# Modulation chunks behind projection tiles, a grouped mLSTM projection, and cross logits one head ahead

### Which function is being tuned?

```python
h = _rmsnorm(x, g_mix[l])
z = h @ w_in[l]
...
y_sb = _merge_heads(_stick_breaking(...))                     # 8 heads of 128
hm = _mlstm(...)                                              # 4 heads of 256
hm = _rmsnorm(hm, ml_norm_g[l].reshape(ML_HEADS, 1, ML_HD))
y_ml = (_merge_heads(hm) * jax.nn.sigmoid(ml_o.astype(jnp.float32))).astype(dt)
kv = _rmsnorm(mem, g_mem[l]) @ w_mem_kv[l]
mem_k, mem_v = jnp.split(kv, 2, axis=-1)
y_x = _merge_heads(_cross_attention(...))                     # 4 heads of 256, 256 memory rows
gates = jax.nn.sigmoid(gate_pre + b_gate[l]).reshape(bsz, seq, N_BRANCH, D_MODEL)
mixed = (gates[:, :, 0] * (y_sb @ w_sb_proj[l])
         + gates[:, :, 1] * (y_ml @ w_ml_proj[l])
         + gates[:, :, 2] * (y_x @ w_x_proj[l]))
x = x + mixed @ w_out[l]
...
mod = (c_act @ w_mod[l] + b_mod[l])[:, None]                  # second block: 1024 -> 6144
```

### What does the change do?

The projections wait for the features of one k tile at a time (`ready`). Modulation steps 12 to 15 move from the gap ahead of the mLSTM projection behind its tiles 4 to 7, in the stream too. The first four tiles of that projection run as a group, k tile by k tile, with the turn of the last head in their midst. The cross logits of a head are computed during the head before, two token tiles to a bank. The memory norm adds all its squares on DVE, and one split of ScalarE stands ahead of the copies of the normed memory.

```diff
-    def tile_unit(q, name, b, hi, lo, cols=S):
+    def tile_unit(q, name, b, hi, lo, cols=S, ready=None):
...
         for k in range(KT):
             w = slice(k * P, (k + 1) * P)
+            if ready:
+                q.wait_ge(*ready(k))
...
-    def group_unit(q, names, hi, lo, ready, cols=S, first=GROUP_FIRST):
+    def group_unit(q, names, hi, lo, ready, cols=S, first=GROUP_FIRST, beside={}):
...
-        for k, i in order:
+        for n, (k, i) in enumerate(order):
+            if n in beside:
+                beside[n](q)
...
+    def sb_proj_pe(q):
         for u in range(KT):
-            tile_unit(q, (name, u), slot_bank(name, u), hi, lo)
+            tile_unit(q, ("sb_proj", u), slot_bank("sb_proj", u), sb_yhi, sb_ylo, ready=lambda k: sb_dve.at("ylo", k))
...
-    def ml_turn_bank(c):
-        return 3 * c
+    def ml_turn_bank(h, c):
+        return 4 + c if h == ML_HEADS - 1 else 3 * c
...
-    def ml_out_pe(q):
-        mod_units(q, 12, 2)
-        mod_units(q, 13, 1)
-        ml_turn_pe(q, ML_HEADS - 1)
-        mod_turn(q, 12, 2)
-        mod_units(q, 14, 2)
-        mod_turn(q, 13, 1)
-        mod_units(q, 15, 1)
-        mod_turn(q, 14, 2)
-        mod_turn(q, 15, 1)
+    GROUP_OF_THREE = [(k, i) for k in range(3) for i in range(3)] + [(k, 3) for k in range(3)]
+
+    def ml_proj_pe(q):
+
+        group_unit(q, [("ml_proj", i) for i in range(4)], mhi, mlo, lambda k: ml_dve.at("ylo", k // 2, k % 2), first=GROUP_OF_THREE,
+                   beside={10: lambda q: ml_turn_pe(q, ML_HEADS - 1)})
+        for u in range(4, KT):
+            tile_unit(q, ("ml_proj", u), slot_bank("ml_proj", u), mhi, mlo)
+            mod_units(q, 8 + u, 6 + u % 2)
 
     def ml_out_act(q):
-        split_high(q, 4)
+        split_high(q)
         ml_high(q, ML_HEADS - 1)
-        split_high(q, 4)
...
-    norm_mem = Norm("mem", mem, M, 196)
+    norm_mem = Norm("mem", mem, M, 196, last=KT - 1)
...
+                if half and n == 3:
+                    x_logits_pe(q, 0)
                 rows_unit(q, ("memv", half, n), 2 * half, MT, memhi, memlo, 2 * n, 512)
...
-                split_high(q)
+                if (h, k) != (3, 0):
+                    split_high(q)
...
                 elif h == 2:
+                    split_high(q)
                     for t in range(KT):
                         norm_mem.high(q, t, memhi)
...
+    def x_logits_pe(q, h):
+
         q.wait_ge(*x_act.at("q", 2 * h + 1))
         q.wait_ge(*x_dve.at("k scaled", h))
-        for tt in range(TT):
-            q.wait_ge(*emptied(4 + tt))
-            fill(4 + tt, "x logits", h, tt)
-            for k in range(2):
-                i = e.matmul(bank[4 + tt][:, 0:M], xq[:, 2 * h + k, tt * P:(tt + 1) * P], xk[:, 2 * h + k, :], start=(k == 0), stop=(k == 1))
-            i.then_inc(*x_pe.up("logits", h, tt))
+        for n in range(2):
+            q.wait_ge(*emptied(4 + n))
+            fill(4 + n, "x logits", h, n)
+            for t in range(2):
+                tok = slice((2 * n + t) * P, (2 * n + t + 1) * P)
+                for k in range(2):
+                    i = q.e.matmul(bank[4 + n][:, t * M:(t + 1) * M], xq[:, 2 * h + k, tok], xk[:, 2 * h + k, :], start=(t == k == 0), stop=(k == 1),
+                                   skip_group_check=True)
+            i.then_inc(*x_pe.up("logits", h, n))
...
+        if h + 1 < X_HEADS:
+            x_logits_pe(q, h + 1)
         mod_turn(q, 20 + h, 2)
         tile_unit(q, ("gate2", 2 * h + 1), 1, hhi, hlo)
...
-        gated_act(q, "ml_proj", mgate, 8, ml_sig)
+        gated_act(q, "ml_proj", mgate, 8, ml_sig, chunks=(1, 2, 1, 0, 3, 3, 3, 2))
         x_in_act(q)
+        x_exp_act(q, 0)
...
-    for j in range(12, 16):
-        rows(("mod", j), "w_mod", j * 256, 256)
     for u in range(KT):
         tile(("ml_proj", u), "w_ml_proj", u * P)
+        if u >= 4:
+            rows(("mod", 8 + u), "w_mod", (8 + u) * 256, 256)
```

More of the change, by code:

```diff
@@ L288, in rows_unit, with __init__ @@
         i.then_inc(*used.up(*name))
-    LAST_ADDED = KT - 3
     NORM_COLS = {"mix": 164, "mem": 168, "ctx": 172, "mlp": 176, "tokens": 180, "ffn": 232, "final": 236}
     class Norm:
-        def __init__(self, name, src, n, at, bufs=2, sums=7, spread=7, preload=True):
-            self.preload = preload
+        def __init__(self, name, src, n, at, bufs=2, sums=7, spread=7, preload=True, last=KT - 3):
+            self.preload, self.last = preload, last
             self.name, self.src, self.n, self.bank, self.bufs, self.to, self.toks = name, src, n, sums, bufs, spread, n // P
@@ L317, in add @@
         def add(self, q, k):
-            if 1 <= k <= LAST_ADDED:
+            if 1 <= k <= self.last:
                 q.wait_ge(*norm_act.at(self.name, "sq", k))
@@ L328, in total @@
             fill(self.bank, self.name, "sum")
-            for k in range(LAST_ADDED, KT):
-                q.wait_ge(*(norm_dve.at(self.name, "sum", k) if k == LAST_ADDED else norm_act.at(self.name, "sq", k)))
-                src = self.acc if k == LAST_ADDED else self.sq[k % self.bufs]
+            for k in range(self.last, KT):
+                q.wait_ge(*(norm_dve.at(self.name, "sum", k) if k == self.last else norm_act.at(self.name, "sq", k)))
+                src = self.acc if k == self.last else self.sq[k % self.bufs]
                 for tt in range(self.toks):
                     i = q.e.matmul(bank[self.bank][:, tt:tt + 1], src[:, tt * P:(tt + 1) * P], ones[:, 0:1],
-                                   start=(k == LAST_ADDED and tt == 0), stop=(k == KT - 1), skip_group_check=True)
+                                   start=(k == self.last and tt == 0), stop=(k == KT - 1), skip_group_check=True)
             i.then_inc(*norm_pe.up(self.name, "total"))
@@ L607, in program, with gated_act @@
     prod = place("prod", 188.5, [P, S])
-    def gated_pe(q, name, hi, lo, ready):
-        q.wait_ge(*ready)
+    def sb_proj_pe(q):
         for u in range(KT):
-            tile_unit(q, (name, u), slot_bank(name, u), hi, lo)
-    def gated_act(q, name, gate_raw, bias_at, sigs, beside=None):
+            tile_unit(q, ("sb_proj", u), slot_bank("sb_proj", u), sb_yhi, sb_ylo, ready=lambda k: sb_dve.at("ylo", k))
+    def gated_act(q, name, gate_raw, bias_at, sigs, beside=None, chunks=KT * (1,)):
         for u in range(KT):
@@ L618, in gated_act @@
             q.e.activation(sigs[u % 2][:], gate_raw[:, u, :], ACT.Sigmoid, bias=col("b_gate", bias_at + u)).then_inc(*gate_act.up(name, u))
-            split_high(q)
+            split_high(q, chunks[u])
             if beside and u:
@@ L788, in ml_head_pe @@
         mod_turn(q, 8 + h, 2)
-    def ml_turn_bank(c):
-        return 3 * c
+    def ml_turn_bank(h, c):
+        return 4 + c if h == ML_HEADS - 1 else 3 * c
     def ml_turn_pe(q, h):
         for c in range(2):
-            b = ml_turn_bank(c)
+            b = ml_turn_bank(h, c)
             q.wait_ge(*ml_dve.at("normed", h, TT - 1))
@@ L885, in ml_rows @@
         for c in range(2):
-            u, b = 2 * h + c, ml_turn_bank(c)
+            u, b = 2 * h + c, ml_turn_bank(h, c)
             q.wait_ge(*ml_pe.at("turned", h, c))
@@ L901, in ml_low, with ml_proj_beside_dve @@
             q.e.tensor_tensor(mlo[:, u, :], rows[:, u, :], mhi[:, u, :].bitcast(F32), ALU.subtract).then_inc(*ml_dve.up("ylo", h, c))
-    def ml_out_pe(q):
-        mod_units(q, 12, 2)
-        mod_units(q, 13, 1)
-        ml_turn_pe(q, ML_HEADS - 1)
-        mod_turn(q, 12, 2)
-        mod_units(q, 14, 2)
-        mod_turn(q, 13, 1)
-        mod_units(q, 15, 1)
-        mod_turn(q, 14, 2)
-        mod_turn(q, 15, 1)
+    GROUP_OF_THREE = [(k, i) for k in range(3) for i in range(3)] + [(k, 3) for k in range(3)]
[5 more added lines that the diff above has]
+            mod_units(q, 8 + u, 6 + u % 2)
     def ml_out_act(q):
-        split_high(q, 4)
+        split_high(q)
         ml_high(q, ML_HEADS - 1)
-        split_high(q, 4)
     def ml_out_dve(q):
         ml_normalise(q, ML_HEADS - 1)
-        mod_copy(q, 12, 2)
         ml_rows(q, ML_HEADS - 1)
-        mod_add(q, 12, 2)
-        mod_copy(q, 13, 1)
         ml_low(q, ML_HEADS - 1)
[L926 to L930, removed]
+    def ml_proj_beside_dve(q, u):
+        if u >= 4:
+            mod_copy(q, 8 + u, 6 + u % 2)
     mem = place("x_mem", 104, [P, KT, M])
@@ L959, in x_in_pe @@
             tile_unit(q, ("xq", 2 * h), x_query_bank(h, 0), hhi, hlo)
+            if h == 0:
+                mod_turn(q, 15, 7)
             if h:
@@ L979, in x_in_pe @@
                     q.wait_ge(*x_act.at("k squared", h))
-                    q.wait_ge(*emptied(4))
-                    fill(4, "x k norms", h)
+                    q.wait_ge(*emptied(6))
+                    fill(6, "x k norms", h)
                     for k in range(2):
-                        i = q.e.matmul(bank[4][:, 0:M], ones[:], xsqk[:, k, :], start=(k == 0), stop=(k == 1))
```

(56 more changed lines are left out.)

### What does the profiler show before the change?

The page is one execution under the profiler, slowest core; times in us unless marked ns, Lnnn a source line. Parts: engine busy times, 40 slices in busy tenths (PEclk is TensorE's granted clock), DMA queues, the critical chain, the costliest instruction groups (busy, mean ns, idle before and its releaser), DMA issues.

```text
span 2214.7 us, 23929 instructions
## 1 busy us (share of the span) xinstructions
PE 2133.3 (96%) x10030; PEld 1724.3 (78%) x10030; DVE 765.9 (35%) x1117; ACT 850.4 (38%) x1273; POOL 845.1 (38%) x351
## 2 busy tenths in 40 slices
PE   6999999999989999999999999997999998999998
PEld 5887777887767877888888886775888886888886
DVE  3002111861522233633012116778422235533202
ACT  4235553644633434434224223345423223333221
POOL 3432224542132723435444442432344442544441
PEclk9999999999999999999999999998999999999998
DMA  4322323231243523333333322231233331333331
GB/s 157 106 76 77 114 78 128 91 99 63 105 152 143 171 95 137 120 96 105 105 95 95 95 77 99 87 113 64 77 97 100 98 95 48 114 95 97 103 96 47
DMA packets 60545, 222.16 MB, mean 100 GB/s; under 512 B 6836, under 2 KB 7348, under 8 KB 60054
## 3 DMA queue, kind: packets, MB, share of 16 engines
q1 hardware_dynamic: 60438, 220.64, 30.5%
HBM read 218.51 MB, written 2.10 MB: 100 GB/s over the span
## 4 chain that ended last, share of the span: by engine, by line
PE 90%; DVE 6%; ACT 2%; issue 1%; DMA 1%; POOL 0%; DVEq 0%; ACTq 0%
PE bank L246 17%; PE bank L247 17%; PE bank L248 17%; PE bank L1285 4%; PE bank L1286 4%; PE bank L1287 4%; PE bank L267 2%; PE bank L285 2%; PE bank L287 2%; PE bank L286 2%; PE bank L268 2%; PE bank L269 2%; PE bank L543 2%; PE bank L333 1%; PE bank L418 1%; PE bank L771 1%
## 5 line engine op out<-in xcount | busy, mean ns | idle before, releaser
L226 POOL TENSOR_TENSOR wlo<-raw,whi 128x1024 fp32r<-128x1024 f32 x347 | 844.9, 2439 | 1334.2 <-ACT whi L221 1333.9
L246 PE MATMUL bank<-hhi,whi 128*128 128x512 f32 x1432 | 564.8, 394 | 5.7 <-DVE gu L2262 2.0
L248 PE MATMUL bank<-hhi,wlo 128*128 128x512 f32 x1432 | 558.1, 390 | 0.0
L247 PE MATMUL bank<-hlo,whi 128*128 128x512 f32 x1432 | 558.0, 390 | 0.0
L221 ACT ACTIVATE whi<-raw 128x1024 fp32r<-128x1024 f32 x347 | 364.7, 1053 | 438.4 <-PE bank L1287 198.5
L246 PEld LDWEIGHTS bank<-hhi,whi 128*128 128x128 f32 x1432 | 269.2, 188 | 67.2 <-issue 8.2
L247 PEld LDWEIGHTS bank<-hlo,whi 128*128 128x128 f32 x1432 | 269.3, 188 | 57.1 <-issue 1.9
L248 PEld LDWEIGHTS bank<-hhi,wlo 128*128 128x128 f32 x1432 | 269.2, 188 | 56.3
L1285 PE MATMUL bank<-ff_uhi,whi 128*128 128x512 f32 x256 | 99.6, 389 | 0.0
L1286 PE MATMUL bank<-ff_ulo,whi 128*128 128x512 f32 x256 | 99.6, 389 | 0.0
L1287 PE MATMUL bank<-ff_uhi,wlo 128*128 128x512 f32 x256 | 99.6, 389 | 0.0
(11 more groups left out here) (492 smaller groups left out, 3334.1 us busy)
## 6 DMA issues: line engine op xcount, KB each, us to landing
raw<-in_stream_dram SPq DMA_DIRECT2D x395, 512.0 KB, 3.5
x<-in_xT_dram SPq DMA_DIRECT2D x4, 512.0 KB, 5.3
resid<-in_xT_dram SPq DMA_DIRECT2D x1, 2048.0 KB, 8.8
out_dram<-result SPq DMA_DIRECT2D x4, 512.0 KB, 2.7
na_bias<-in_rpb_dram SPq DMA_DIRECT2D x2, 896.0 KB, 5.6
x_mem<-in_memT_dram SPq DMA_DIRECT2D x1, 1024.0 KB, 4.8
ctx<-in_ctxT_dram SPq DMA_DIRECT2D x1, 1024.0 KB, 6.3
consts<-in_consts_dram SPq DMA_DIRECT2D x1, 640.0 KB, 10.1
```

The lines of the kernel that those rows point to most:

```text
L226: q.e.tensor_tensor(wlo[c % SLOTS][:], raw[c % SLOTS][:], whi[c % SLOTS][:].bitcast(F32), ALU.subtract).then_inc(*lo_made.up(*NAMES[c]))
L246: e.matmul(out, wh[:, w], hi[:, k, 0:cols], start=(k == 0), stop=False)
L247: e.matmul(out, wh[:, w], lo[:, k, 0:cols], start=False, stop=False)
L248: i = e.matmul(out, wl[:, w], hi[:, k, 0:cols], start=False, stop=(k == KT - 1))
```

### What were the times without the change?

| | |
|---|---|
| time, median of 3 runs | 2221.44 us |
| the profiled execution: its time / its span | 2216.5 / 2214.7 us |
| TensorE busy | 2133.3 us, 96% of the span |
| DVE / ScalarE / GpSimd busy | 765.9 / 850.4 / 845.1 us |
| mean granted TensorE clock | 0.982 |
| high part of a chunk (L221, ScalarE), mean | 1053 ns |
| low part of a chunk (L226, GpSimd), mean | 2439 ns |
| start to start of matmuls in a tile, most of the time | 0.23 us |
| the same from 624.58 to about 629.4 us, and from 725.02 to about 728.6 us | 0.43 us |

### What happened to the run time?

About level: a run takes 0.41% less time than it did.

The changed kernel takes 2210.94 us (median of 5 runs, 2210.51 to 2214.39). The kernel before took 2221.44 us (median of 5 runs, 2219.94 to 2224.42). The ratio is 0.9959 with a 95% interval of 0.9948 to 0.9970: faster by 0.41%, about 9 us by the ratio and 10.5 us between the medians.

A forecast was written before the change was run, and what follows sets the result against it. TensorE, busy for 96% of the span, was taken to bound the kernel. Sum: 2221.4 - 23 + 3.4 + 8.4 + 4 = 2214 us, 8 times in 10 between 2206 and 2219.

The forecast's parts named there:

- memory stage: Before query tile 7 and in the memory norm: 1.95 us wait, about 1.8 us slow clock, 0.9 us thin matmuls go.
- first projection: Waiting feature by feature at the first (stick-breaking) projection hides 2.8 us of TensorE's wait.
- mLSTM part: Ahead of the mLSTM projection 3.8, 3.0 and 0.9 us waits and 2.4 us slow clock go; 3.4, 8.4, 4 us come.
- group of four tiles: At the mLSTM projection's start, weights split only after ScalarE's last root make TensorE wait about 3.4 us.
- cross heads: In cross attention, logits computed a head ahead hide the 4.6 us TensorE waits behind the softmax.
- late slots: Chunks following a modulation chunk in their slot land late: projection tiles 6, 7, query tiles 0, 1; 4 x 2.1 = 8.4 us.
- slow clock behind new waits: TensorE's slow-clock stretches after the mLSTM projection's and queries' new waits, estimated to add 4 us.

### Why was the prediction right on the time, and where a step was wrong?

**What made the kernel faster.** Two small edits of order earn the gain, and the largest edit costs. The kernel before, run beside these parts, took 2219.47 us (2220.03 us for the memory stage). With the feature-wise wait of the first projection alone it took 2215.80 us (ratio 0.9982, about 4 us less); with the memory stage's two edits alone (one split ahead of the copies of the normed memory, all squares added on DVE) 2214.56 us (0.9976, about 5 us less); with the mLSTM part alone (the group of four tiles, the modulation steps behind tiles 4 to 7) 2222.46 us (1.0019, about 4 us slower). The cross heads gained only 0.8 us in the trace. The three single parts add up to about -5 us, the whole change to about -9 us. With an interval of about 3 us to either side for the mLSTM part and of about 2 us for the others and for the whole, the remaining 4 us are within the noise; how much belongs to the cross heads was not measured alone and stays open.

**The mLSTM part, forecast as a trade of about 10 us of old waits and slow clock for 16 us of new ones: right in its direction.** The group of four tiles was to wait 3.4 us for its low parts, and it waited 3.45 us. The last 1.12 us, up to 613.35 us, were for the low part of its third tile; ahead of that it waited 0.79 us for a bank that ScalarE had still to copy and 1.54 us until DVE had copied the turned modulation columns out of a bank. These two waits were not forecast, but they lie ahead of 613.35 us, so without them TensorE would have waited about as long for that low part. The late slots were forecast at four tiles of 2.1 us, together 8.4 us. They were three: 2.29 us at projection tile 6, 1.33 us at query tile 0, 2.83 us at query tile 1, together 6.45 us. Projection tile 7 didn't wait: its low part was made at 658.96 us, and the wait ahead of tile 6 and its slow matmuls had put tile 7's start back to 661.54 us. When modulation steps 14 and 15 were left out, so that no split chunk followed a modulation chunk in its slot, all three waits vanished and the stretch from the group to the end of the queries lost 9.7 us, 7.6 us more than the work left out. In the changed kernel ScalarE waited 30.9 us for the loads of projection tiles 6 and 7 and query tiles 0 and 1, so its splits were not late by themselves. Which part of the 2.83 us belongs to the 1024 KB load of the memory rows just ahead in the queue stays open.

**The slow clock behind new waits, an estimate of 4 us: too small.** In this part the trace shows three stretches at the lower of the two levels (1.2 GHz by a doubled distance of matmuls, 0.43 us against 0.23 us): 14 matmuls after the group's waits, 8 after 2.29 us and 8 after 2.83 us, each 0.2 us longer, together 6 us. The wait of 1.33 us, and in the kernel before the four waits of 1.1 us behind the softmax, were followed by none. TensorE: Matmul & The Clock Gate in the Trainium skill, section "HAM oscillation — how this bites in real kernels", describes a wait for data after which the next tile starts at half rate. The trace agrees for the tiles behind the group's waits and behind the 2.29 us; behind the 2.83 us the matmuls slowed only about 1 us into the tile.

**The first projection, forecast at 2.8 us: the mechanism right, the term too small.** After the 2.82 us wait the old kernel's first 7 matmuls were 0.43 us apart, a cost that the forecast put at nothing; these went as well (about 1.4 us), and with this edit alone the runs show about 4 us.

**The memory stage, forecast at 1.95 us of wait, 1.8 us of slow clock and 0.9 us of thin matmuls, together 4.65 us: right.** The stretch that holds it is 4.3 us shorter with these edits alone, and the timed gain is 5.3 us with an interval of 3.1 to 7.3 us. The three terms were measured together; of them the trace shows the wait of 1.95 us gone.

**The cross heads, forecast to win the whole 4.6 us behind the softmax by computing each head's logits one head ahead: wrong.** Three of the four heads won their 1.1 us. Head 0 has no head before it. Its logits were moved ahead of the last tile of the memory values, but its exponentials stand on ScalarE behind two copies that wait for that tile. They started at 786.97 us although their bias was ready at 783.2 us, and TensorE waited 2.86 us instead of 1.14 us, with a slow clock behind it. With these exponentials ahead of the two copies, and nothing else changed, the wait was gone, the stretch of the memory keys and values and the cross heads took 126.1 us instead of 130.7 us, and the kernel 2208.21 us against 2210.94 us. The forecast had followed TensorE's order and had not asked where head 0's work stands on ScalarE.

**Why 2214 us was close.** The two wrong sizes on the gain side were the heads (3.8 us less) and the first projection (1 to 2 us more); on the cost side the late slots were 2 us less and the slow clock 2 us more. With these sizes the sum comes to about 2216 us, 5 us above the 2210.94 us that were measured. It took its sizes from a trace whose execution, at 2216.5 us, was 4.9 us quicker than the median that it began with, and the two traces differ by only 4.6 us where the medians differ by 10.5 us. What makes up these 5 us the runs don't show. So that 2214 us came within 3 us is in part luck: errors of both signs nearly cancelled.

### What carries over to other kernels?

When raw and processed chunks share a ring of slots, look at what leaves the slot of each chunk: one that must be loaded and split in time has to follow a chunk whose slot comes free early, and a reordering of the stream changes that for every chunk behind it. When work is pulled a step ahead on one engine, pull the steps behind it ahead on the other engines too, and look at the first turn of the loop by itself. Single waits of TensorE of 1.95 to 2.86 us cost 1.4 to 1.8 us more each here, as a stretch at the lower clock followed; one of 1.33 us had none behind it.

### What was not expected of the hardware?

The same stretch of waits costs a varying amount. Ahead of the mLSTM projection before, waits of 7.7 us were followed by 4.9 us at the lower level, and in the changed kernel waits of 3.45 us with matmuls between them by 6 us. From 605 to 640 us, where that projection starts, the mean granted clock was 0.90 in the kernel before, and 0.80 and 0.85 with the first projection's wait or the memory stage's edits alone, though the code of that stretch is the same in all three. In the trace of the changed kernel a slow stretch appears near 473 us, behind thin matmuls of 4 columns and without a wait ahead of it; the trace of before has none there. It is not the change's doing: with the mLSTM part alone or the memory stage's edits alone, whose code up to there is that of before, it appears too (0.91 from 465 to 485 us against 1.00).
